# Attention: adjacent queries in a tile, one loop for all heads, and sums shared with GpSimd

**Trace summary.** One profiled execution on the slowest core, in us unless ns is written; L12 is line 12 of the kernel. 1 busy time (PEld: TensorE's weight loads), 2 busy tenths in 40 slices (PEclk: granted clock), 3 DMA queues, 4 the chain that ended last, 5 costly groups with the idle time before them and its releaser, 6 DMA issues. The chain is left out here.

```text
span 3822.1 us, 49658 instructions
## 1 busy us (share of the span) xinstructions
PE 3570.7 (93%) x17409; PEld 2592.1 (68%) x17409; DVE 2665.1 (70%) x5046; ACT 1470.7 (38%) x3062; POOL 788.4 (21%) x517
## 2 busy tenths in 40 slices
PE   6999999698999999989969999996989999999899
PEld 5988788465566655548869887884656665555587
DVE  4549888785455488867745498897864554888676
ACT  5631134481344344441146311344824343444311
POOL 0000000004677710001100000000047786000010
PEclk8999999787999999999989999997879999999899
DMA  7545467417321222124555354685142221220243
GB/s 246 194 143 180 160 189 215 126 36 220 93 56 35 46 46 58 34 77 146 170 161 194 141 179 162 188 217 126 36 88 55 61 57 36 57 46 13 88 171 137
DMA packets 340098, 447.49 MB, mean 117 GB/s; under 512 B 131808, under 2 KB 270464, under 8 KB 323232
## 3 DMA queue, kind: packets, MB, share of 16 engines
q1 hardware_dynamic: 318048, 322.28, 27.5%
q0 software_dynamic: 17216, 122.17, 11.9%
q10 hardware_dynamic: 4608, 0.13, 0.1%
HBM read 290.46 MB, written 153.90 MB: 116 GB/s over the span
## 5 line engine op out<-in xcount | busy, mean ns | idle before, releaser
L2455 ACT ACTIVATE attn_Pb<-attn_ST 128x1024 f32<-128x1024 f32 x544 | 547.3, 1025 | 958.6 <-PE attn_ST L2278 537.0
L1994 POOL TENSOR_TENSOR attn_acc<-attn_acc,attn_Pb 128x1024 f32<-128x1024 f32 x240 | 577.7, 2407 | 172.3 <-ACT attn_Pb L2455 159.6
L2481 DVE TENSOR_REDUCE attn_mx<-attn_p 128x1 f32<-128x512 f32 x448 | 288.1, 684 | 323.6 <-PE attn_p L2214 323.0
L2292 PE MATMUL attn_OT<-attn_Pb,attn_V 128*64 128x512 f32 x2176 | 512.3, 602 | 0.0
L2490 DVE TENSOR_REDUCE attn_mx<-attn_p 128x1 f32<-128x1024 f32 x272 | 332.2, 1221 | 127.5 <-PE attn_p L2214 122.2
L1080 DVE SCALAR_TENSOR_TENSOR gate_GY<-gate_win,w_in_fw,gate_GY 128x1096 f32<-128x1096 f32 x240 | 311.0, 1356 | 0.4
L1994 DVE TENSOR_TENSOR attn_acc<-attn_acc,attn_Pb 128x1024 f32<-128x1024 f32 x240 | 292.1, 1217 | 25.4 <-ACT attn_Pb L2455 24.8
L2292 PEld LDWEIGHTS attn_OT<-attn_Pb,attn_V 128*64 128x64 f32 x2176 | 137.8, 136 | 247.9 <-issue 218.0
L619 PE MATMUL chan_b<-w_in_turned,w_in_hi 128*128 128x256 f32 x896 | 257.2, 287 | 17.6 <-DVE chan_hl L835 12.8
L620 PE MATMUL chan_b<-w_in_turned,w_in_lo 128*128 128x256 f32 x896 | 254.3, 284 | 0.0
L621 PE MATMUL chan_b<-chan_hl,w_in_hi 128*128 128x256 f32 x896 | 253.2, 283 | 0.0
(11 more groups left out here) (394 smaller groups left out, 7646.0 us busy)
## 6 DMA issues: line engine op xcount, KB each, us to landing
w_in_turned<-scratch_HT POOLq DMA_DIRECT2D x66, 1024.0 KB, 5.4
scratch_HT<-w_in_turned SPq DMA_DIRECT2D x34, 512.0 KB, 2.7
scratch_HT<-chan_hl SPq DMA_DIRECT2D x34, 512.0 KB, 4.7
scratch_G<-gate_GT SPq DMA_DIRECT2D x34, 512.0 KB, 3.1
out_G<-scratch_G SPq DMA_DIRECT2D x30, 512.0 KB, 5.0
scratch_QM<-head_QST SPq DMA_DIRECT2D x34, 384.0 KB, 3.7
scratch_KM<-head_KST SPq DMA_DIRECT2D x34, 384.0 KB, 4.8
w_in_raw<-in_w_in SPq DMA_DIRECT2D x96, 128.0 KB, 3.1
```

The lines of the kernel that those rows point to most:

```text
L1994: ins = eng.tensor_tensor(sums[:, :], sums[:, :], prob[:, :], ALU.add)
L2292: mm = pe.matmul(OT[o * HD:(o + 1) * HD, :], V[par][:, kt, :], Pb[unit % NPB][:, o * 512:(o + 1) * 512], start=(kt == 0), stop=(kt == NKT ...
L2455: act.activation(Pb[unit % NPB][:, :], ST[unit % 2][:, :], ACT.Exp).then_inc(q["exp_done"], 1)
L2481: ins = dve.tensor_reduce(mx[B % 2][:, t, 2 * w + c:2 * w + c + 1], half, AX.X, ALU.max)
```

**Timings so far.**

| What | Value |
|---|---|
| median of 3 runs | 3820.04 us (3816.06 to 3820.45) |
| profiled execution | 3823.78 us, span 3822.1 us |
| TensorE busy, whole span | 3570.7 us (93%) |
| VectorE busy / GpSimd busy | 2665.1 us (70%) / 788.4 us (21%) |
| 952 to 1285 us (96-row heads, layer 0): TensorE, VectorE, GpSimd busy | 329.44, 167.33, 244.04 of 333 us |
| 1285 to 1656 us (mostly 64-row heads): TensorE, VectorE, GpSimd busy | 369.12, 301.71, 56.93 of 371 us |
| weight load of a fill, L2214 (96x128, every eighth query), median | 312 ns |
| weight load of the context's scores, L2222 (96x128 or 64x128, adjacent queries), median | 188 ns |
| addition on VectorE, L1994, mean | 1217 ns |
| addition on GpSimd, L1994, mean | 2407 ns |
| maximum over 1024 (L2490) / 512 (L2481), mean | 1221 / 684 ns |

**Task.**

```python
def block_attention(q, k, v, scale):
    ...
    def one_block(qblk):
        s = jnp.einsum('bqgrd,bkgd->bgrqk', qblk, k).astype(jnp.float32) * scale
        p = jax.nn.softmax(s, axis=-1).astype(v.dtype)
        return jnp.einsum('bgrqk,bkgd->bqgrd', p, v)
```

**Change tried.** A query tile takes 128 adjacent queries, not every eighth. The negated maxima are then turned in blocks of 32x32 on VectorE and go into the row with four DMAs, not one. All heads use the loop of the 96-row heads: tile by tile, value products in bursts, and maxima in halves for all blocks but the first. Fills of 64-row heads use all 128 rows (high and low queries against the high keys twice) where two row groups of 64 ran side by side. In 64-row heads GpSimd adds up tiles 5, 7, 8, 10, 11, 13 and 14 into the other `acc`, VectorE the ten others, and `add_shares` joins both at the end of the block.

```diff
-    DVE_ADDS = list(range(1, NKT))
-    NADD = len(DVE_ADDS)
     NPB = 6
     RM = QK + 1
+    POOL_TILES = [5, 7, 8, 10, 11, 13, 14]
...
-        mneg = s.sb("mneg", [P, NT_Q], F32R)
+        mneg, mturn = s.sb("mneg", [P, 32], F32R), s.sb("mturn", [P, 32], F32R)
...
+        def pool_tiles(B):
+
+            return list(range(NKT)) if is_mla(B // PER) else POOL_TILES
+
+        def dve_tiles(B):
+
+            return [] if is_mla(B // PER) else [t for t in range(NKT) if t not in POOL_TILES]
+
+        def pool_sums(B):
+
+            return min(B, NMLA * PER) * (NKT - 1) + max(0, B - NMLA * PER) * (len(POOL_TILES) - 1)
+
+        def dve_sums(B):
+
+            return max(0, B - NMLA * PER) * (NKT - len(POOL_TILES))
+
+        def wait_added(eng, B, t):
+
+            if t in pool_tiles(B):
+                eng.wait_ge(q["pool_acc_done"], pool_sums(B) + max(1, pool_tiles(B).index(t)) + START)
             else:
-                eng.wait_ge(q["acc_done"], (B - NMLA * PER) * NADD + k + START)
-
-        def add(eng, B, u):
-
-            sums, k = acc[B % 2], DVE_ADDS.index(u)
-            if k:
-                wait_added(eng, B, k)
-            unit = B * NKT + u
-            prob = Pb[unit % NPB]
-            eng.wait_ge(q["exp_done"], unit + 1 + START)
-            if u == 1:
-                if B >= 2:
+                eng.wait_ge(q["acc_done"], dve_sums(B) + max(1, dve_tiles(B).index(t)) + START)
+
+        def wait_summed(eng, B):
+
+            eng.wait_ge(q["pool_acc_done"], pool_sums(B + 1) + START)
+            eng.wait_ge(q["acc_done"], dve_sums(B + 1) + START)
+
+        def add(eng, B, t):
+
+            on_pool = t in pool_tiles(B)
+            tiles = pool_tiles(B) if on_pool else dve_tiles(B)
+            k = tiles.index(t)
+            if k == 0:
+                return
+            shared = on_pool and not is_mla(B // PER)
+            sums = acc[(B + shared) % 2]
+            eng.wait_ge(q["exp_done"], B * NKT + t + 1 + START)
+            prob = Pb[(B * NKT + t) % NPB]
+            if k == 1:
+                if shared:
+                    eng.wait_ge(q["den_turned"], 2 * B + START)
+                elif B >= 2:
                     eng.wait_ge(q["den_turned"], 2 * B - 2 + START)
-                ins = eng.tensor_tensor(sums[:, :], Pb[(unit - 1) % NPB][:, :], prob[:, :], ALU.add)
+                    if dve_sums(B) and not on_pool:
+                        eng.wait_ge(q["acc_done"], dve_sums(B) + START)
+                ins = eng.tensor_tensor(sums[:, :], Pb[(B * NKT + tiles[0]) % NPB][:, :], prob[:, :], ALU.add)
             else:
+                wait_added(eng, B, tiles[k - 1])
                 ins = eng.tensor_tensor(sums[:, :], sums[:, :], prob[:, :], ALU.add)
-            ins.then_inc(q["pool_acc_done" if is_mla(B // PER) else "acc_done"], 1)
+            ins.then_inc(q["pool_acc_done" if on_pool else "acc_done"], 1)
 
         AHEAD = 2
 
         def in_halves(B):
 
-            return 1 <= B < NMLA * PER
+            return 1 <= B < NSB
...
+            return r if B == 0 else NKT + 2 * (B - 1) * NKT + 2 * r
...
-            return rows[:, b * QB + t:(b + 1) * QB:NT_Q]
+            return rows[:, b * QB + t * P:b * QB + (t + 1) * P]
...
-                    for i in range(NT_Q):
-                        t = i if in_halves(B) else i // 2 + i % 2 * (NT_Q // 2)
-                        if in_halves(B) and i == NT_Q // 2:
+                    for t in range(NT_Q):
+                        if in_halves(B) and t == NT_Q // 2:
                             mm.then_inc(q["p1_done"], 1)
                             pe.wait_ge(q["red_done"], filled(B, r) + START)
-                        if is_mla(h):
-                            qt, kt = tile_queries(Q1[par][0:QK, :], b, t), K1[par][0:QK, LAT:KEYS]
-                        elif t < NT_Q // 2:
-                            qt, kt = tile_queries(Q1[par][0:HD, :], b, t), K1[par][0:HD, LAT:KEYS]
-                        else:
-                            qt, kt = tile_queries(Q2[par][HD:P, :], b, t), K1[par][HD:P, LAT:KEYS]
+                        qt, kt = tile_queries(Q1[par][rows, :], b, t), K1[par][rows, LAT:KEYS]
                         mm = pe.matmul(out[:, t * P:(t + 1) * P], qt, kt, start=True, stop=True)
                 else:
                     t, w = divmod(r - 1, WIDE)
...
                             mm.then_inc(q["p1_done"], 1)
                             pe.wait_ge(q["red_done"], filled(B, r) + START)
                         k0 = w * 1024 + c * 512
-                        if is_mla(h):
-                            qt, kt = tile_queries(Q1[par][0:QK, :], b, t), K1[par][0:QK, k0:k0 + 512]
-                        elif c == 0:
-                            qt, kt = tile_queries(Q1[par][0:HD, :], b, t), K1[par][0:HD, k0:k0 + 512]
-                        else:
-                            qt, kt = tile_queries(Q2[par][HD:P, :], b, t), K1[par][HD:P, k0:k0 + 512]
+                        qt, kt = tile_queries(Q1[par][rows, :], b, t), K1[par][rows, k0:k0 + 512]
...
-                    wait_added(pe, B, NADD)
+                    wait_summed(pe, B)
...
-                if is_mla(h):
-                    for u in range(NKT):
-                        fill_ahead(B, u)
-                        if B * NKT + u >= 2:
-                            pe.wait_ge(q["exp_done"], B * NKT + u - 1 + START)
-                        scores(B, u)
-                        if modulate and u % 2 == 0:
-                            products(B, u)
-                        if B and u == 4:
-                            if modulate and B == 1:
-                                pe.wait_ge(q["m_row_ready"], 4 + START)
-                            elif modulate and B == 2:
-                                pe.wait_ge(q["grown_ready"], 4 + START)
-                            turn_sums(B - 1, 0)
-                        if B and u == 8:
-                            turn_sums(B - 1, 1)
-                        if B and u == 9:
-                            turn(B - 1)
-                        if B and u == 1:
-                            for v in range(NKT - 5, NKT):
-                                pv(B - 1, v)
-                        elif u in (5, 9, 13):
-                            for v in range(u - 5, u - 1):
-                                pv(B, v)
-                    continue
-                for u in range(0, NKT, 2):
+                for u in range(NKT):
                     fill_ahead(B, u)
-                    for v in range(u, min(u + 2, NKT)):
-                        pe.wait_ge(q["exp_done"], B * NKT + v - 1 + START)
-                        scores(B, v)
+                    if B * NKT + u >= 2:
+                        pe.wait_ge(q["exp_done"], B * NKT + u - 1 + START)
+                    scores(B, u)
                     if last and u == 4:
                         context_scores()
                     elif last and u == 12:
                         context_turn()
                     elif last and u == 16:
                         context_values()
-                    if u == 2:
+                    if modulate and u % 2 == 0:
+                        products(B, u)
+                    if B and u == 4:
+                        if modulate and B == 1:
+                            pe.wait_ge(q["m_row_ready"], 4 + START)
+                        elif modulate and B == 2:
+                            pe.wait_ge(q["grown_ready"], 4 + START)
                         turn_sums(B - 1, 0)
-                    if u == 4:
+                    if B and u == 8:
                         turn_sums(B - 1, 1)
-                    if u == 6:
+                    if B and u == 9:
                         turn(B - 1)
-                    if u < NKT - 1:
-                        fill_ahead(B, u + 1)
-                    if u == 0:
-                        for v in range(NKT - 5 if is_mla((B - 1) // PER) else NKT - 1, NKT):
+                    if B and u == 1:
+                        for v in range(NKT - 5, NKT):
                             pv(B - 1, v)
-                    elif u < NKT - 1:
-                        pv(B, u - 2)
-                        pv(B, u - 1)
-                pv(B, NKT - 3)
-                pv(B, NKT - 2)
+                    elif u in (5, 9, 13):
+                        for v in range(u - 5, u - 1):
+                            pv(B, v)
+            for v in range(NKT - 5, NKT - 1):
+                pv(NSB - 1, v)
...
+                act.wait_ge(q["mrow_turned"], B + 1 + START)
                 at, to = (QK, Q1) if is_mla(h) else (0, Q2)
-                act.dma_start(to[h % 2][at:at + 1, b * QB:(b + 1) * QB].rearrange("r (p t) -> r p t", t=NT_Q).bitcast(F32),
-                              mneg[:, :].bitcast(F32)).then_inc(q[f"mrow_ready{B % 2}"], 16)
+                to_row = to[h % 2][at:at + 1, b * QB:(b + 1) * QB].rearrange("r (t i k) -> r i t k", i=4, k=32).bitcast(F32)
+                for i in range(4):
```

(109 more changed lines are left out.)

**Forecast.** The prediction took TensorE, without gaps in both layers' attention, to bound the kernel. Gains of 16, 3 and 3 us made 22 us a layer, 44 for two, giving 3775 us; range 3730 to 3805.

**After the run.** The edit cost 1.3% of the run time.

The kernel takes 3868.95 us (median of 4 runs, 3868.36 to 3871.67) against 3820.24 us before: slower, ratio 1.0131 (95% interval 1.0114 to 1.0149). The profiled execution took 3868.55 us, its span 3866.8 us, 44.7 us longer than before.

The account below looks back on a forecast made before the run.

Parts of the forecast that it names:

- Adjacent queries in 96-row heads: Weight loads of 96-row heads' fills get short: 2.3 us in each of seven blocks, 16 us a layer.
- the last 96-row block: The last 96-row block of a layer, which fills for a 64-row head: an estimated 3 us more gained.
- The failed step: 64-row blocks: TensorE about 42 us, VectorE about 37, forecast some 45 with waits; gain 3 us a layer.
- The 42: TensorE's time for a 64-row block by its matmuls' starts, with longer batches and fills without row groups: about 42 us.
- the wait at the end: At a 64-row block's end VectorE awaits the last exponential and adds twice before freeing the maxima's halves: about 3 us.
- The additions' wait for GpSimd: 64-row blocks: VectorE's additions wait for GpSimd's, three or four a block by 0.9 us, costing 3 us.
- The slower outcome: All ten VectorE passes stretched by 0.9 us plus the block's-end wait: 64-row block 49 us, 3846 us; slower chance 0.07.

**Why the prediction was wrong.**

The prediction was 3775 us (faster, chance 0.87); measured were 3868.95 us.

- **Adjacent queries in 96-row heads: right.** Expected were 16 us a layer plus 3 us in the last 96-row block. A fill's weight load went from 312 to 187 ns, the eight small matmuls of a block's first fill from 2.13 to 1.11 us, a block from 51.8 to 49.6 us, and these blocks gave 18.5 us a layer. This is read from the traces; no run changed the queries alone.
- **The failed step: that VectorE's work in a 64-row block hides behind TensorE's.** The prediction gave TensorE 42 us a block and VectorE 37, named 3 us of waiting at the block's end and 3 us for additions that wait for GpSimd's, and forecast some 45 us. That is 42 plus one of the two; it doesn't say how the other enters. The block took 51.33 us, 6.1 more than before. The 42 holds as a sum of unhindered starts, the wait at the end was seen with its right length, 3.00 us, and VectorE's busy time in the block fell from 40.31 to 34.97 us. (It was counted from 17 additions a block; there were 16, and the net of six fewer holds.) What was put at nothing are the other waits, each engine for the other, and the slow matmuls behind a gap.
- **The main cause is TensorE's order in the 64-row heads.** With that order alone put back (two key tiles at a time, value products in pairs and at the block's end) and everything else of the change kept, the kernel took 3776.16 us, 92.8 us less than the change and 1.1% less than before (ratio 0.9887, 0.9870 to 0.9903); the block took 44.49 us. That this lies beside the 3775 us forecast is luck: the forecast was for the other order, with a block of 45.
- **One part is the block's end.** TensorE has no value products left there, VectorE must add two tiles and join the sums before it frees the maxima's buffer, and TensorE stands for 3.00 us. Then the granted clock is 0.58 on average for 3 us, that is, mostly at 1.2 of its 1.2 and 2.4 GHz, and the pairs of scores are 0.86 us apart, not 0.46. With the last addition and the joining moved into the next block the granted clock stayed at 1.00 there, the kernel took 3824.1 us, 44.9 us less, and its blocks 3.9 us less: 2.7 us of idle time and 1.2 us of slow matmuls. The prediction priced the first and not the second. The Trainium skill, "TensorE: Matmul & The Clock Gate" (section "What's actually happening", table of the two states), gives 1.2 GHz for the idle state and 2.4 for the busy one. The matmuls here, about half as fast behind the gap (0.86 against 0.46 us), agree.
- **The other part is the lockstep in between.** The maxima's buffer holds one fill, so during a burst of four or five tiles (3.6 to 4.6 us) VectorE runs dry, up to 6.07 us, and between bursts a unit of it (two halves and an addition, 2.3 us from start to start) is longer than TensorE's 1.4 us of fill and scores. Fills that wait for a half take 0.94 us, not 0.47 to 0.57. By the list of starts in the kernel with the later joining, whose block is 47.39 us, this is about 4 us of the 5.4 above 42; the other 1.2 us is a wait for the row of maxima, which reaches the queries by DMA only after the shorter last units. Value products in pairs, with the block's end as it was, removed the wait for the row and brought the slowest of the other fills down to 0.71 us; that kernel took 3836.55 us, 32 us less than the change. Comparing busy sums, 37 against 42, hid this: each engine waits in turn.
- **The additions' wait for GpSimd was over-priced.** Expected were 3 us a block, from a subtraction that took 2096 ns beside GpSimd's additions. The additions averaged 1276 ns in the blocks, 59 ns over the 1217, about half a microsecond for eight of them; their median was 1216, so few were stretched. In the faster kernel with the old order they averaged 1420. The slower outcome was named in the prediction for this reason, with 49 us a block, and came for another. The Trainium skill, "SBUF — State Buffer" (section "SBUF: two separate sides"), says that a VectorE operation with two SBUF inputs and a GpSimd operation that reads SBUF exclude each other for a whole instruction. The longer additions agree in kind: one that began 0.60 us before a GpSimd addition ended took 1.68 us.
- **Sharing as such helped, little.** With all additions back on VectorE in the new order, and nothing to join, the kernel took 3897.69 us, 29 us more than the change. In the old order this was not run.

The later joining alone gave back 44.9 us and the pairs alone 32, together 77 of the 92.8 us that the old order gave back; the two edits were not run together. So it stays open how the 3 us between the block with the later joining (47.39) and that with the old order (44.49) divide between the pairs of value products and the pairs of scores.

**What to carry to other kernels.**

A written order on one engine is a buffer for the others: before loops are merged, look at what the engine does while its partner finishes the block's last work, and keep independent work there. When two engines pass a buffer back and forth with little depth, compare them unit by unit between bursts, not by their sums over a block. A gap of a few microseconds on TensorE is priced with the slow matmuls behind it.

**What was not expected of the hardware.**

Idle time of 3.00 us was paid again by 1.2 us of slower matmuls behind it (granted clock 0.58, then 0.91, then 1.00). A single gap of 2.98 us, in the kernel with value products in pairs, did the same (0.50 over the next 3 us). A weight load of 128 queries took 312 ns with every eighth query and 187 ns with adjacent ones, yet behind scores the fill only became 0.03 us shorter; 0.15 us were gained behind a burst of value products. In the trace the load starts 0.21 us ahead of its fill behind scores (1482.39 against 1482.60 us) and only with it behind a burst (both 1481.11 us).
